# One compression unit's weights in the arena, a gate unit in its ring slot, and 30 convolution taps on GpSimd

## The diff under test

The second compression unit (unit 16) is loaded into `w1_away`, a view of the arena tile `mixed`, once all rotary terms that used `mixed` are done; it takes no ring slot. The first gate unit (unit 19) is loaded into the slot that unit 16 had, right behind compression unit 15; its high part is made by ScalarE at unit 15 instead of 17, its low part by VectorE at unit 16 instead of 17. GpSimd does taps 1 to 30 of the fourth chunk of channels, as a multiplication into `tapped` and an addition for each tap; VectorE does those of the other three chunks, with another spread over the units. Two pairs of semaphores are merged, and the counts of slot uses follow.

```diff
+M2_AWAY = M2_W1 + 1
+GATE_HI_AT, GATE_LO_AT = {M2_W1: M2_GATE}, {M2_W1 + 1: M2_GATE}
...
-CONV_TAPS = {8: 7, 9: 5, 10: 5, 11: 5, 12: 5, 13: 4, 14: 3, 15: 2, 16: 3, 17: 3, 18: 4, 19: 7, 20: 8, 21: 7, 22: 6, 23: 7,
-             24: 6, 25: 8, 26: 8, 27: 8, 28: 8, 29: 1}
+DVE_CHUNKS = BRC - 1
+CONV_TAPS = {8: 4, 9: 4, 10: 4, 11: 4, 12: 4, 13: 3, 14: 3, 15: 2, 16: 3, 17: 3, 18: 4, 19: 4, 20: 5, 21: 5, 22: 5, 23: 5,
+             24: 5, 25: 5, 26: 5, 27: 6, 28: 6, 29: 1}
...
+        w1_away = view(m2["mixed"], j=CJ // 2, n=CMP_HID)
...
+        tapped = consts[:, C2_N:C2_N + SEQ]
...
-                for v in range(2):
-                    for part in range(2):
-                        src = A["nsa_cmp_w1_2"][bass.ds(l, 1), v, part * D:(part + 1) * D, :]
-                        load2(l, s, UNIT, src.rearrange("a (j p) c -> p (a j) c", p=P))
-                        s += 1
+                load2(l, M2_W1, UNIT, w1_rows(l, 0, 0))
+                load2(l, M2_GATE, UNIT, gate_cols(l, BRANCH_ORDER[0], 0))
+                load2(l, M2_W1 + 2, UNIT, w1_rows(l, 1, 0))
+                sp.wait_ge(rope2_done, (l + 1) * len(ROPES))
+                sp.dma_start(w1_away, w1_rows(l, 0, 1)).then_inc(w1_in, 16)
+                load2(l, M2_W1 + 3, UNIT, w1_rows(l, 1, 1))
...
+                    if i == M2_AWAY:
+                        pe.wait_ge(w1_in, 16 * (l + 1))
+                    else:
+                        pe.wait_ge(raw_ready[slot], 16 * (uses2(l, i) + 1))
...
+                        w = w1_away[:, jl, :] if i == M2_AWAY else raw[:, slot, jl * CMP_HID:(jl + 1) * CMP_HID]
...
             def mixer2(l):
                 def next_split(i):
-                    if i + 2 in PLAIN_UNITS:
+                    s = GATE_HI_AT.get(i, i + 2)
+                    if s in PLAIN_UNITS or i + 2 == M2_GATE:
                         return
...
+            def last_taps(l):
+
+                c = BRC - 1
+                pool.wait_ge(c_ready, l + 1)
+                pool.wait_ge(conv_step, l * CONV_STEPS + BRC)
+                for tap in range(1, CONVW):
+                    w = par_col(C_CONVW + l * (CONVW * BRC) + tap * BRC + c)
+                    done = 2 * (l * (CONVW - 1) + tap - 1)
+                    if done:
+                        pool.wait_ge(pool_tap, done)
+                    pool.tensor_tensor(tapped, cpad[:, c, tap:tap + SEQ], w.broadcast_to([P, SEQ]), ALU.mult).then_inc(pool_tap, 1)
+                    pool.wait_ge(pool_tap, done + 1)
+                    pool.tensor_tensor(conv_acc[:, c, :], conv_acc[:, c, :], tapped, ALU.add).then_inc(pool_tap, 1)
...
-                        if conv_at == CONVW * BRC:
-                            dve.wait_ge(conv_step, (l + 1) * CONVW * BRC)
+                        if conv_at == (CONVW - 1) * DVE_CHUNKS:
+                            dve.wait_ge(conv_step, (l + 1) * CONV_STEPS)
+                            dve.wait_ge(pool_tap, 2 * (l + 1) * (CONVW - 1))
                             sum_chunks(conv_acc, 0)
```

More of the change, by code:

```diff
@@ L63 @@
 CONVW = 31
+NBR = 4
+BRC = 4
 CONV_PAD = CONVW - 1
 POOL_WINDOWS = (2, 4, 8, 16)
-NBR = 4
-BRC = 4
 PAR_TILES = (16, 104, 96, 124, 124, 88, 88, 88, 88)
@@ L91 @@
 CONV_FROM = 7
-CONV_TAPS = {8: 7, 9: 5, 10: 5, 11: 5, 12: 5, 13: 4, 14: 3, 15: 2, 16: 3, 17: 3, 18: 4, 19: 7, 20: 8, 21: 7, 22: 6, 23: 7,
-             24: 6, 25: 8, 26: 8, 27: 8, 28: 8, 29: 1}
+DVE_CHUNKS = BRC - 1
+CONV_TAPS = {8: 4, 9: 4, 10: 4, 11: 4, 12: 4, 13: 3, 14: 3, 15: 2, 16: 3, 17: 3, 18: 4, 19: 4, 20: 5, 21: 5, 22: 5, 23: 5,
+             24: 5, 25: 5, 26: 5, 27: 6, 28: 6, 29: 1}
+CONV_STEPS = BRC + (CONVW - 1) * DVE_CHUNKS
 LN_AT = 29
@@ L390, in hybrid_network @@
         on_half = table(C2_AT, "half", 2)
+        assert C2_N + SEQ <= C1_N
+        tapped = consts[:, C2_N:C2_N + SEQ]
         quads = table(C2_AT, "quads", QUAD)
@@ L457, in hybrid_network @@
         (small_in, post_step, pad_zero, conv_first, conv_gate, conv_up,
-         taken2, cmp_doubled, rope2_terms, rows_swapped, sinks_negated, rope2_done, blk_ready, hid_kept, gelu_done,
-         kcvb_done, kcvb_taken, sc_scored, hid_turned, sc_step, sc_exp, sc_den, sc_pt, ptc_taken, s2_done, ln_summed, mn2_step, p2_done,
+         taken2, cmp_doubled, rope2_terms, rows_swapped, sinks_negated, rope2_done, blk_ready, gelu_done,
+         kcvb_done, kcvb_taken, sc_scored, hid_steps, sc_step, sc_exp, sc_den, sc_pt, ptc_taken, s2_done, ln_summed, mn2_step, p2_done,
          rec2_done, p2_normed, t2_done, pt2_taken, pv2_done, ob2_hi, ob2_ready, cg_on, c_ready, conv_step,
@@ L463, in hybrid_network @@
             "small_in post_step pad_zero conv_first conv_gate conv_up "
-            "taken2 cmp_doubled rope2_terms rows_swapped sinks_negated rope2_done blk_ready hid_kept gelu_done "
-            "kcvb_done kcvb_taken sc_scored hid_turned sc_step sc_exp sc_den sc_pt ptc_taken s2_done ln_summed mn2_step p2_done "
+            "taken2 cmp_doubled rope2_terms rows_swapped sinks_negated rope2_done blk_ready gelu_done "
+            "kcvb_done kcvb_taken sc_scored hid_steps sc_step sc_exp sc_den sc_pt ptc_taken s2_done ln_summed mn2_step p2_done "
             "rec2_done p2_normed t2_done pt2_taken pv2_done ob2_hi ob2_ready cg_on c_ready conv_step "
@@ L471, in hybrid_network @@
         k_swapped = sem("k_swapped")
+        w1_in, pool_tap = sem("w1_in"), sem("pool_tap")
         block = ctx.enter_context(nc.Block())
@@ L529, in uses2 @@
         def uses2(l, s):
-            return DEPTH * (L1_UNITS // RING) + l * (L2_UNITS // RING) + s // RING
+            away = (l + int(s > M2_AWAY)) * int(s % RING == M2_AWAY % RING)
+            return DEPTH * (L1_UNITS // RING) + l * (L2_UNITS // RING) + s // RING - away
         def splits2(l, s):
             def unsplit(before):
-                return sum(x % RING == s % RING for x in PLAIN_UNITS if x < before)
+                return sum(x % RING == s % RING for x in PLAIN_UNITS if x < before and x != M2_AWAY)
             return uses2(l, s) - l * unsplit(L2_UNITS) - unsplit(s)
@@ L599, in load2 @@
                 slot = s % RING
-                if s - RING in PLAIN_UNITS:
+                if s - RING in PLAIN_UNITS and s - RING != M2_AWAY:
                     sp.wait_ge(used[slot], uses2(l, s))
@@ L605, in load2, with w1_rows, gate_cols @@
                     load(slot, n, splits2(l, s), src)
+            def w1_rows(l, v, part):
+                src = A["nsa_cmp_w1_2"][bass.ds(l, 1), v, part * D:(part + 1) * D, :]
+                return src.rearrange("a (j p) c -> p (a j) c", p=P)
+            def gate_cols(l, n, i):
+                if n:
+                    return cols(A["w_gate_2"], l, n * D + i * UC)
+                return A["w_gate_2"].rearrange("l (k p) c -> (l k) p c", p=P)[bass.ds(l * KC, KC), :, i * UC:(i + 1) * UC] \
+                    .rearrange("k p c -> p k c")
             def block_of(w, l, r0, k, c0, n):
@@ L705, in _ @@
                 s += 1
-                for v in range(2):
-                    for part in range(2):
-                        src = A["nsa_cmp_w1_2"][bass.ds(l, 1), v, part * D:(part + 1) * D, :]
-                        load2(l, s, UNIT, src.rearrange("a (j p) c -> p (a j) c", p=P))
-                        s += 1
+                load2(l, M2_W1, UNIT, w1_rows(l, 0, 0))
[4 more added lines that the diff above has]
+                load2(l, M2_W1 + 3, UNIT, w1_rows(l, 1, 1))
+                s = M2_GATE
                 for n in BRANCH_ORDER:
                     for i in range(4):
[L713 to L718, removed]
+                        if s > M2_GATE:
+                            load2(l, s, UNIT, gate_cols(l, n, i))
                         s += 1
@@ L1324, in compress @@
                     slot, rows = i % RING, KVH * NCMP
-                    pe.wait_ge(raw_ready[slot], 16 * (uses2(l, i) + 1))
+                    if i == M2_AWAY:
+                        pe.wait_ge(w1_in, 16 * (l + 1))
+                    else:
+                        pe.wait_ge(raw_ready[slot], 16 * (uses2(l, i) + 1))
                     for jl in range(CJ // 2):
@@ L1329, in compress @@
                         b = (v * CJ + j) * rows
+                        w = w1_away[:, jl, :] if i == M2_AWAY else raw[:, slot, jl * CMP_HID:(jl + 1) * CMP_HID]
                         last = pe.matmul(bank(4, v * CMP_HID, CMP_HID)[q * QUAD:q * QUAD + n, :], blk_flat[:, b:b + n],
-                                         raw[:, slot, jl * CMP_HID:(jl + 1) * CMP_HID], start=j < 4, stop=j >= CJ - 4,
-                                         skip_group_check=True)
-                    last.then_inc(used[slot], 1)
+                                         w, start=j < 4, stop=j >= CJ - 4, skip_group_check=True)
+                    if i != M2_AWAY:
+                        last.then_inc(used[slot], 1)
                 def hidden_turn():
-                    pe.wait_ge(hid_kept, l + 1)
+                    pe.wait_ge(hid_steps, 2 * l + 1)
                     n = KVH * NCMP
```

(37 more changed lines are left out.)

## The program it belongs to

```python
def nsa_compress(k, pos, w1, w2):
    ...
    blk = jnp.swapaxes(k[:, idx], 2, 3) + pos.astype(k.dtype)
    flat = blk.reshape(bsz, n_cmp, g, CMP_LEN * dk)
    return jax.nn.gelu(flat @ w1, approximate=True) @ w2

def conformer_conv(u, conv_w, conv_b, ln_g, ln_b):
    a, gte = jnp.split(u, 2, axis=-1)
    c = a * jax.nn.sigmoid(gte)
    c = causal_depthwise_conv(c, conv_w, conv_b)
    return jax.nn.silu(layer_norm(c, ln_g, ln_b))

def second_block(...):
    ...
        up = jnp.einsum("bsnc,ncd->bsnd", branches, w_branch[l])
        gates = jax.nn.sigmoid((h @ w_gate[l]).reshape(bsz, seq, N_BRANCH, D_MODEL))
        mix = jnp.einsum("bsnd,bsnd->bsd", gates, up) @ w_o[l]
```

## Baseline

| | us |
|---|---|
| median of 3 runs | 2052.9 (2052.39 to 2054.95) |
| the profiled execution, its own time | 2056.0 |
| its span | 2054.2 |
| TensorE busy in the span | 2032.7 (99%) |
| VectorE busy | 1457.2 (71%) |
| ScalarE busy | 1135.8 (55%) |
| GpSimd busy | 129.6 (6%) |
| 1168 to 1200 us (first layer's compression): TensorE busy, mean granted clock | 26.1 of 32, 0.89 |
| 1090 to 1168 us (the units before): TensorE, VectorE busy | 78.0, 69.1 of 78 |

### Profiler output for the unedited kernel

One profiled execution on the slowest core, in us unless ns is written; L12 is line 12 of the kernel. 1 busy time (PEld: TensorE's weight loads), 2 busy tenths in 40 slices (PEclk: granted clock), 3 DMA queues, 4 the chain that ended last, 5 costly groups with the idle time before them and its releaser, 6 DMA issues.

```text
span 2054.2 us, 39717 instructions
## 1 busy us (share of the span) xinstructions
PE 2032.7 (99%) x17273; PEld 1964.4 (96%) x17276; DVE 1457.2 (71%) x1865; ACT 1135.8 (55%) x1447; POOL 129.6 (6%) x114
## 2 busy tenths in 40 slices
PE   9999999999999999999999999999999989999998
PEld 8999999999999999999999889999999979999998
DVE  6556867655655586675557899678778879868776
ACT  5445464543544446464346566766557665756555
POOL 0001000100110010010000000001000000000100
PEclk9999999999999999999999999999999999999999
DMA  7665644565565665267665444455655554445652
GB/s 255 203 210 170 208 143 147 189 200 187 184 205 186 201 197 158 94 201 231 221 190 181 146 165 143 156 174 186 224 194 159 168 185 159 150 150 171 222 187 103
DMA packets 287104, 369.78 MB, mean 180 GB/s; under 512 B 10530, under 2 KB 258770, under 8 KB 286930
## 3 DMA queue, kind: packets, MB, share of 16 engines
q1 hardware_dynamic: 281858, 361.47, 53.7%
q10 hardware_dynamic: 5072, 5.77, 0.9%
HBM read 365.38 MB, written 1.05 MB: 178 GB/s over the span
## 4 chain that ended last, share of the span: by engine, by line
PE 95%; DVE 1%; DMA 1%; ACT 1%; issue 1%; ACTq 0%; DVEq 0%
PE ps L739 28%; PE ps L740 27%; PE ps L741 27%; PE ps L911 1%; PE ps L909 1%; PE ps L850 1%; PE ps L907 1%; PE ps L852 1%; PE ps L851 1%; PE ps L1281 1%; PE ps L1314 1%; PE ps L1293 1%; DMA arena<-arena 1%; DMA raw<-in_w_gate 1%; PE ps L1128 0%
## 5 line engine op out<-in xcount | busy, mean ns | idle before, releaser
L739 PE MATMUL ps<-hhi,whi 128*128 128x256 f32 x3774 | 1058.1, 280 | 1.4 <-DVE hlo L2242 1.3
L740 PE MATMUL ps<-hlo,whi 128*128 128x256 f32 x3774 | 1046.1, 277 | 0.0
L741 PE MATMUL ps<-hhi,wlo 128*128 128x256 f32 x3774 | 1045.9, 277 | 0.0
L2149 DVE TENSOR_TENSOR wlo<-raw,whi 128x2048 fp32r<-128x2048 f32 (+1 forms) x333 | 754.1, 2265 | 395.0 <-ACT whi L1506 395.0
L1506 ACT ACTIVATE whi<-raw 128x2048 fp32r<-128x2048 f32 (+2 forms) x338 | 635.9, 1885 | 537.8 <-PE ps L741 435.5
L739 PEld LDWEIGHTS ps<-hhi,whi 128*128 128x128 f32 x3774 | 709.0, 188 | 9.1 <-issue 5.4
L741 PEld LDWEIGHTS ps<-hhi,wlo 128*128 128x128 f32 x3774 | 710.1, 188 | 0.2
L740 PEld LDWEIGHTS ps<-hlo,whi 128*128 128x128 f32 x3774 | 709.0, 188 | 1.2 <-issue 0.5
L739 PE MATMUL ps<-hidhi,whi 128*128 128x256 f32 x880 | 243.2, 276 | 0.0
L741 PE MATMUL ps<-hidhi,wlo 128*128 128x256 f32 x880 | 243.0, 276 | 0.0
L740 PE MATMUL ps<-hidlo,whi 128*128 128x256 f32 x880 | 243.0, 276 | 0.0
(11 more groups left out here) (315 smaller groups left out, 2125.2 us busy)
## 6 DMA issues: line engine op xcount, KB each, us to landing
raw<-in_ffn_w_up SPq DMA_DIRECT2D x88, 1024.0 KB, 5.3
raw<-in_w_in SPq DMA_DIRECT2D x68, 1024.0 KB, 5.2
raw<-in_ffn_w_down SPq DMA_DIRECT2D x66, 1024.0 KB, 5.0
raw<-in_ffn_w_gate SPq DMA_DIRECT2D x43, 1024.0 KB, 5.3
raw<-in_w_gate SPq DMA_DIRECT2D x32, 1024.0 KB, 5.4
raw<-in_w_branch SPq DMA_DIRECT2D x16, 1024.0 KB, 5.0
raw<-in_nsa_cmp_w SPq DMA_DIRECT2D x8, 1024.0 KB, 5.3
raw<-in_w_out SPq DMA_DIRECT2D x6, 1024.0 KB, 5.0
```

What stands on the lines that cost most here:

```text
L739: pe.matmul(o, w_hi, m_hi, start=start, stop=False, skip_group_check=True)
L740: pe.matmul(o, w_hi, m_lo, start=False, stop=False, skip_group_check=True)
L741: return pe.matmul(o, w_lo, m_hi, start=False, stop=stop, skip_group_check=True)
L2149: dve.tensor_tensor(wlo[:, slot, 0:n], raw[:, slot, 0:n], whi[:, slot, 0:n].bitcast(F32), ALU.subtract) \
```

## A guess before measuring

The prediction took TensorE, busy for 99% of the span, to bound the kernel. Its terms, 2 x (4.1 + 0.8) = 9.8 us won, less about 1 for waits that appear, gave 2044 us, range 2040 to 2050.

## On the chip

Run time went up by 0.66%.

The changed kernel takes 2068.63 us (median of 4 runs, 2064.0 to 2069.41), the kernel before beside it 2053.89 us. The ratio is 1.0066, with a 95% interval of 1.0051 to 1.0081: slower by about 14 us. The profiled execution's span went from 2054.2 to 2067.6 us.

The account below looks back on a forecast made before the run.

Parts of the forecast that it names:

- a wait of TensorE that the compression unit's move would end: Second block's mixer, before the first job's product with V: 8.2 us in two times, about 4.1 us per layer won.
- ending early enough: GpSimd's 60 operations per layer should end well before the layer norm, which follows only at unit 29.
- off the path: The 30 taps of 479 ns taken from VectorE do not shorten the time, TensorE being busy there.
- the strongest way to the other side: GpSimd and VectorE slow each other over the same tiles, weight splits come late; about 2057 us; slower had 0.09.
- The sum: Mixer of two layers: 2 x (4.1 + 0.8) = 9.8 us won, less about 1 for waits that appear.
- TensorE's starving: If VectorE, 69 of 78 us busy, makes the weight splits late, TensorE lacks work for some 12 us.
- the early gate split: First gate unit split two units earlier, while ScalarE waits anyway; probabilities and tanh at about 1175.5, ahead of TensorE.
- the last unit's compression matmuls: Eight matmuls after the wait, 1.90 us instead of 1.07; without the pause about 0.8 us more won per layer.
- The wait before the turn of the compression's hidden rows: The 2.1 us there stay, since the last compression unit still holds slot 0 for the third gate unit.
- the 41 to 50 us estimated: Time for GpSimd's 60 operations per layer, taken at half of 1349 ns each.

## Review

### Why the prediction was wrong

**The main cause.** The prediction said faster, 2044 us from 2052.9, for a wait of TensorE that the compression unit's move would end; the kernel became slower, 2068.63 us beside 2053.89. GpSimd's 60 operations per layer run beside VectorE where VectorE has no room, and a VectorE instruction with two operands in SBUF then takes 0.3 to 0.4 us longer (taps 769 ns for 476, weight splits 2650 for 2287). In 38 us ahead of the compression VectorE was busy for 36.3 us with 75 instructions before, and for 37.8 us with 43 after. It fell behind, the first attention job's probabilities began some 10 us later, and TensorE's waits in this part of the two layers grew from 11.2 to 20.8 us. With the 60 operations left out and everything else of the change kept, the kernel took 2044.96 us; with GpSimd's taps alone put into the kernel before it took 2065.1, beside 2055.55 for the kernel before. Sixty operations a layer on columns of GpSimd's own, which nobody waited for, put into the kernel before with all taps left to VectorE, held these up as much (809 ns) and cost 26 us, so it is the two engines' running side by side and not the data.

**The step that failed.** The prediction priced GpSimd's work at nothing, as ending early enough, called the taps taken off VectorE "off the path", and kept the two engines' slowing each other over the same tiles as the strongest way to the other side, with about 2057 us and a chance of 0.09 for slower. The sum had no term for it. It was what happened, except that the tiles need not be the same: it is enough that VectorE reads two operands from SBUF while GpSimd works on others there. When GpSimd's work ends did not matter (it ended at 1177.8 us in the first layer, early as forecast); what it ran beside did. The profile before had the number against it: the mean of 69 us busy in 78 hid a first half with 7 us of slack (32.8 of 40) and a second half, where most of GpSimd's work falls, with under 2 (36.3 of 38). And the new spread takes only 8 of the 30 taps a layer out of units 8 to 13, ahead of the compression (31 planned there before, 23 after; units 14 to 18 keep their 15). That frees 3.8 us (8 times 479 ns), while the 29 taps done beside GpSimd in the first layer alone lost 8.5 us (29 times 293 ns) and four splits 1.5 us.

**Its size.** The prediction put TensorE's starving at some 12 us in all. Of the 20.8 us of waits measured, 5.0 are there too with GpSimd's operations left out, so about 16 us are theirs. And it set the loss against a gain of which nothing was left. The wait to be won was 8.2 us before the first attention job's product with V, where a late gate transfer kept ScalarE from the tanh that the product needs. With GpSimd's taps alone in the kernel before, TensorE comes so late to that product that it waits there only 2.1 us, and all its waits come to 20.5 us; with the transfer moved forward as well they come to 20.8.

**What was right.** The move of the compression unit and the early gate split do what was argued. Without the convolution part they took the kernel to 2046.46 us beside 2055.55, a gain of 9.1 us (interval 6 to 13) where the sum gave 8.8. The 8.2 us before that product disappear, the tanh is done at 1172.8 us, ahead of the product at 1173.8, and the last unit's compression matmuls go from 1.90 to 1.07 us. The wait before the turn of the compression's hidden rows stays, as forecast, at 3.3 us for 2.1. That the 30 taps taken off VectorE bring nothing by themselves also held: 2044.96 us without them, 2046.46 with them, in overlapping ranges. GpSimd's taps took 50.7 us of busy time in the first layer (27.2 and 23.5), just above the 41 to 50 us estimated; the time for which VectorE held them up is in it.

**What is not settled.** Of the 13.4 us between the two profiled spans 9.6 are waits of TensorE. The other 3.8 are some 6 us lost in the second layer beyond its waits, less 2.0 us by which this execution was earlier ahead of the two layers. The 6 us go with TensorE's granted clock, which in the second layer's compression was 0.83 over 40 us after the change and 0.89 over 32 us before. Two profiles with waits of one size support that: GpSimd's taps alone, with 20.5 us of waits and a mean clock of 0.997, had a span of 2062.7 us, the whole change, with 20.8 and 0.994, one of 2067.6. The clock differs from run to run of the changed kernel (2064.0 us at a mean of 0.997, 2068 to 2069 at 0.993 to 0.994). Why it stayed lower for longer in some runs is open.

### What to carry to other kernels

An idle engine was not free here: work moved to GpSimd was paid by VectorE, instruction by instruction, where VectorE read two SBUF operands at the same time. Count VectorE's instructions of that kind in the stretch where the moved work will run, price each at a third of a microsecond, as measured here beside GpSimd operations on 128 x 256 float32 (what others would cost no run shows), and set that against VectorE's slack in that very stretch, not against a longer average. And where a change has two halves, ask whether one delays the engine that the other was to spare a wait: here a gain of 9 us vanished in that way.

### What the runs showed of the hardware that was not expected

VectorE's hold-up does not grow with its instruction: 0.35 us on the one of 4 columns (162 to 515 ns) and 0.36 on those of 2048 (2287 to 2650). So many short instructions suffer most. An operand in PSUM takes an instruction out of it altogether (688 ns beside GpSimd, 689 without).

GpSimd pays too, and its hold-up does grow with VectorE's instruction: an operation of 128 x 256 float32 took 0.61 to 0.64 us while VectorE worked from PSUM, mostly 0.67 to 0.70 between VectorE's taps of 256 columns, 0.94 to 0.97 beside its rotary instructions of 512, and 2.54 to 2.57 where it waited out a split of 2048.
